# First stage of a two-block transformer kernel: x turned in three parts, modulation pieces reordered around the value unit

**Profiler page.** One profiled execution on the slowest core, in us unless ns is written; L12 is line 12 of the kernel. 1 busy time (PEld: TensorE's weight loads), 2 busy tenths in 40 slices (PEclk: granted clock), 3 DMA queues, 4 the chain that ended last, 5 costly groups with the idle time before them and its releaser, 6 DMA issues.

```text
span 3444.9 us, 47364 instructions
## 1 busy us (share of the span) xinstructions
PE 3207.2 (93%) x20605; PEld 2172.5 (63%) x20609; DVE 1435.6 (42%) x2129; ACT 1059.0 (31%) x1830; POOL 251.2 (7%) x174
## 2 busy tenths in 40 slices
PE   7998999999799999999999988888889999989998
PEld 6886678888334344377668862323238757858886
DVE  4486655565202011256765541111144454453333
ACT  4714532222221211164542231100022454342323
POOL 1100000121000000010000210000002010120000
PEclk9999999999899999999999998999999999999999
DMA  8240024334899998734015549999963111323322
GB/s 227 57 142 22 1 62 111 110 99 146 313 397 361 399 351 344 226 62 141 1 25 162 162 157 411 421 421 421 421 253 93 36 43 50 98 61 95 97 97 68
DMA packets 398464, 616.98 MB, mean 179 GB/s; under 512 B 99663, under 2 KB 289457, under 8 KB 373553
## 3 DMA queue, kind: packets, MB, share of 16 engines
q1 hardware_dynamic: 392576, 597.50, 49.4%
q0 software_dynamic: 5184, 15.79, 1.3%
q10 hardware_dynamic: 496, 0.66, 0.1%
HBM read 606.55 MB, written 7.34 MB: 178 GB/s over the span
## 4 chain that ended last, share of the span: by engine, by line
PE 79%; DMA 10%; DVE 6%; ACT 3%; issue 1%; POOL 1%; DVEq 0%; SPq 0%; ACTq 0%; POOLq 0%
PE ps L625 32%; PE ps L2012 7%; PE ps L2399 5%; PE ps L1224 4%; DMA ring<-in_w_e_up 4%; DMA ring<-in_w_e_down 3%; PE ps L1313 3%; PE ps L2015 3%; PE ps L2048 3%; PE ps L1274 3%; PE ps L679 3%; PE ps L1488 3%; PE ps L646 2%; PE ps L2007 2%; PE ps L2054 2%; PE ps L2044 2%
## 5 line engine op out<-in xcount | busy, mean ns | idle before, releaser
L625 PE MATMUL ps<-xh,wh 128*128 128x512 f32 x1912 | 636.3, 371 | 22.9 <-DVE xl L2245 12.5
L625 PE MATMUL ps<-xh,wl 128*128 128x512 f32 x1912 | 629.1, 367 | 0.0
L625 PE MATMUL ps<-xl,wh 128*128 128x512 f32 x1912 | 628.7, 367 | 0.0
L598 DVE TENSOR_TENSOR wl<-ring,wh 128x1024 fp32r<-128x1024 f32 (+1 forms) x259 | 318.5, 1230 | 302.1 <-ACT wh L589 301.5
L589 ACT ACTIVATE wh<-ring 128x1024 fp32r<-128x1024 f32 (+1 forms) x259 | 272.0, 1050 | 427.9 <-PE ps L625 170.5
L625 PEld LDWEIGHTS ps<-xh,wh 128*128 128x128 f32 x1912 | 329.9, 189 | 102.3 <-issue 21.8
L625 PEld LDWEIGHTS ps<-xh,wl 128*128 128x128 f32 x1912 | 329.2, 189 | 60.8
L625 PEld LDWEIGHTS ps<-xl,wh 128*128 128x128 f32 x1912 | 329.4, 189 | 58.2 <-issue 0.5
L2012 PE MATMUL ps<-ring,arena 128*32 128x512 f32 x1344 | 177.3, 599 | 1.0 <-ACT arena L1763 0.9
L2007 PE MATMUL ps<-ring,arena 128*64 128x512 f32 x704 | 161.5, 600 | 11.7 <-DMA ring<-in_w_e_up 7.9
L755 DVE SCALAR_TENSOR_TENSOR tmp<-ring,cs,tmp 128x512 f32<-128x512 f32 x224 | 167.4, 795 | 1.9
(11 more groups left out here) (321 smaller groups left out, 4638.4 us busy)
## 6 DMA issues: line engine op xcount, KB each, us to landing
ring<-in_w_e_gate SPq DMA_DIRECT2D x87, 1024.0 KB, 14.4
ring<-in_w_e_up SPq DMA_DIRECT2D x85, 1024.0 KB, 14.7
ring<-in_w_e_down SPq DMA_DIRECT2D x85, 1024.0 KB, 15.7
ring<-in_w_in SPq DMA_DIRECT2D x112, 512.0 KB, 4.1
arena<-in_w_e_up SPq DMA_DIRECT2D x43, 1024.0 KB, 12.1
arena<-in_w_e_down SPq DMA_DIRECT2D x43, 1024.0 KB, 14.5
arena<-in_w_e_gate SPq DMA_DIRECT2D x41, 1024.0 KB, 14.1
ring<-in_w_ada SPq DMA_DIRECT2D x80, 512.0 KB, 4.3
```

What stands on the lines that cost most here:

```text
L598: e.tensor_tensor(in_heads(X, u, m.WL[:, o:o + many]), heads_of(X, u, halves.aps[s], many), in_heads(X, u, m.WH[:, o:o + many].bitcast(F32 ...
L625: i = e.matmul(ps[0:M, a:b], w[:, k, 0:M], h[:, k, a:b], start=k == 0 and p == 0, stop=k == 7 and p == 2)
```

**Old kernel.**

| what | before |
|---|---|
| device time, median of 3 | 3450.92 us (3449.02 to 3453.31) |
| profiled execution, its own time | 3446.91 us |
| its span | 3444.9 us |
| granted TensorE clock, mean | 0.982 |
| TensorE (PE) busy | 3207.2 us, 93% |
| VectorE (DVE) busy | 1435.6 us, 42% |
| ScalarE (ACT) busy | 1059.0 us, 31% |
| first multiplication of the value unit | at 30.45 us of the span |
| first VectorE instruction of block 4's modulation | at 46.79 us |

**Computes.**

```python
silu_c = jax.nn.silu(c)
silu_cc = jax.nn.silu(c_ctx)
for l in range(DEPTH):                       # DEPTH = 2, D = 1024
    mod = silu_c @ w_ada[l] + b_ada[l]       # w_ada: (2, 1024, 6144)
    sh1, sc1, gt1, sh2, sc2, gt2 = [m[:, None, :] for m in jnp.split(mod, 6, axis=-1)]
    modc = silu_cc @ w_ada[l] + b_ada[l]
    shc1, scc1, gtc1, shc2, scc2, gtc2 = jnp.split(modc, 6)
    hc = modulate(rmsnorm(xc, g_mix[l]), shc1, scc1)     # h * (1 + scale) + shift
    pc = hc @ w_in[l]
    h = modulate(rmsnorm(x, g_mix[l]), sh1, sc1)
    p = h @ w_in[l]                          # its value columns are "the value unit"
    ...                                      # attention, convolution, merge, experts
```

**Patch.** x is turned in three parts: blocks 0 to 3 ahead of the modulation, of which the first three do the x tokens before ctx has come, then blocks 4 and 5, and blocks 6 and 7 only behind the value unit's blocks 0 and 1, through one held PSUM tile ("late") that ScalarE copies out. Four pieces of half 1 go ahead of the value unit, and the other four behind its blocks 1 and 2. The spreading of the norm's rows (line 987) now comes behind all pieces of half 0. The splitting of the value unit's second weight half moves from behind block 3 to behind block 4's multiply on VectorE, the copy of the second set of parameter columns (line 949) moves from block 3 to block 0, and all eight pieces of half 1 are loaded ahead of the second weight half.

```diff
@@ -413,7 +413,7 @@
                **{(0, k): ADA_L[:, 1024 * (k - 3):1024 * (k - 3) + 1024] for k in range(3, 8)},
                **{(1, k): AR(6144 + 1024 * k, 1024) for k in range(6)},
                **{(1, k): ADA_H[:, 3072 + 1024 * (k - 6):3072 + 1024 * (k - 6) + 1024] for k in (6, 7)}}
-        ORDER = {0: [(0, k) for k in range(5)], 1: [(0, k) for k in range(5, 8)] + [(1, k) for k in range(6)], 2: [(1, 6), (1, 7)]}
+        ORDER = {0: [(0, k) for k in range(5)], 1: [(0, k) for k in range(5, 8)] + [(1, k) for k in range(KD)]}
         PARTS = ((0,), (1,))
 
         def ada_columns(h, k):
@@ -885,6 +885,7 @@
                         enumerate(("qg_a", "kg_a", "qg_b", "kg_b")) for a in (128, 192) for x in (0, 1)]
 
         SUMS = sm[:, 32:38]
+        LATE = {0: 6, 1: 7}
         VALUE = lambda h: KD // len(PARTS) * h
 
         def act_start(e):
@@ -907,15 +908,19 @@
             e.activation(RC, SUMS, ACT.Ln, bias=eps[:, 0:1], scale=1.0 / D).then_inc(*n_ln.up("n0"))
             e.wait_ge(*n_ln.at("n0"))
             e.activation(RC, RC, ACT.Exp, scale=-0.5).then_inc(*n_rs.up("n0", "columns"))
+            act_high(e, WX[0], 0, 0)
+            act_mod(e, 0)
             e.wait_ge(*p_n.at("n0", "rows"))
             e.activation(rst, bank.of["norm", "n0"][:, 0:T0], ACT.Copy).then_inc(*n_rs.up("n0"))
-            act_high(e, WX[0], 0, 0)
-            for part in range(len(PARTS)):
-                act_mod(e, part)
-                for k in range(VALUE(part), VALUE(part + 1)):
-                    act_split_mod(e, 0, k)
-                    if k == 3:
-                        act_high(e, WX[0], 0, 1)
+            for k in range(KD):
+                if k == 4:
+                    act_mod(e, 1)
+                    act_high(e, WX[0], 0, 1)
+                act_split_mod(e, 0, k)
+                if k in LATE:
+                    t = LATE[k]
+                    e.wait_ge(*p_xt.at("st", t))
+                    e.activation(XT[:, t, :], bank.of["late"][:, 0:T0], ACT.Copy).then_inc(*c_st.up("st", "xt", t))
             e.wait_ge(*d_st.at("st", "PT"))
 
         def dve_start(e):
@@ -927,24 +932,28 @@
             e.wait_ge(*d_st.at("st", "cs0"))
             e.tensor_tensor(csv[:, :, 0:2], bank.of["cond"][:, 0:16].rearrange("p (w k) -> p k w", w=2),
                             sm[:, 0:16].rearrange("p (w k) -> p k w", w=2), ALU.mult).then_inc(*d_st.up("st", "cs"))
-            e.wait_ge(*p_pt.at("st", "bias"))
-            e.tensor_copy(PT[:, 0:128], bank.of["bias"][:, 0:128]).then_inc(*d_st.up("st", "bias"))
-            for k in range(KD):
+            for k in range(KD - len(LATE)):
+                if k == 4:
+                    e.wait_ge(*p_pt.at("st", "bias"))
+                    e.tensor_copy(PT[:, 0:128], bank.of["bias"][:, 0:128]).then_inc(*d_st.up("st", "bias"))
                 e.wait_ge(*p_xt.at("st", k))
                 e.tensor_copy(XT[:, k, :], bank.of["xt", k][:, 0:T0]).then_inc(*d_st.up("st", "xt", k))
             dve_low(e, WX[0], 0, 0)
             e.wait_ge(*d_st.at("st", "bias"))
-            e.wait_ge(*d_st.at("st", "xt", KD - 1))
-            e.wait_ge(*n_rs.at("n0"))
+            e.wait_ge(*d_st.at("st", "xt", KD - 1 - len(LATE)))
             for part in range(len(PARTS)):
                 dve_mod(e, part)
+                e.wait_ge(*n_rs.at("n0"))
                 for h in PARTS[part]:
                     e.wait_ge(*d_mod.at("mod", 0, "A", h))
                 dve_split_mod(e, 0, range(VALUE(part), VALUE(part + 1)), dve_between)
 
         def dve_between(e, k):
-            if k == 3:
+            if k in (4, 5):
+                e.wait_ge(*c_st.at("st", "xt", k + 2))
+            if k == 4:
                 dve_low(e, WX[0], 0, 1)
+            if k == 0:
                 e.wait_ge(*p_pt.at("st", "rows"))
                 e.tensor_copy(PT[:, 128:256], bank.of["rows"][:, 0:128]).then_inc(*d_st.up("st", "PT"))
 
@@ -965,20 +974,27 @@
             e.wait_ge(s_c, 16)
             e.wait_ge(s_cond, 32)
             e.transpose(ps[:, 0:16], rows[0:16, 128:256], ident[0:16, 0:16]).then_inc(*p_pt.up("st", "cond"))
-            ps, _ = bank.take("bias", d_st.at("st", "bias"))
+            for k in range(3):
+                bank.take(("xt", k), d_st.at("st", "xt", k))
+            e.wait_ge(s_x, 16)
+            for k in range(3):
+                pe_x_turn(e, k, range(4))
+            e.wait_ge(s_ctx, 16)
+            for k in range(3):
+                pe_x_turn(e, k, range(4, 6))
+            pe_x_take(e, 3)
+            pe_x_turn(e, 3, range(6))
+            e.wait_ge(*d_st.at("st", "cs"))
+            pe_mod(e, 0, range(4))
+            ps, when = bank.take("bias", d_st.at("st", "bias"))
+            for w in when:
+                e.wait_ge(*w)
             e.wait_ge(s_bias, 48)
             e.transpose(ps[:, 0:128], rows[:, 0:128], ident).then_inc(*p_pt.up("st", "bias"))
-            e.wait_ge(s_x, 16)
-            e.wait_ge(s_ctx, 16)
-            for k in range(KD):
-                ps, when = bank.take(("xt", k), d_st.at("st", "xt", k))
-                for w in when:
-                    e.wait_ge(*w)
-                for c in range(6):
-                    i = e.transpose(ps[:, c * 128:(c + 1) * 128], xload[:, c, k * 128:(k + 1) * 128], ident)
-                i.then_inc(*p_xt.up("st", k))
-            e.wait_ge(*d_st.at("st", "cs"))
-            pe_mod(e, 0, range(4))
+            for k in range(4, KD - len(LATE)):
+                pe_x_take(e, k)
+                pe_x_turn(e, k, range(6))
+            pe_mod(e, 0, range(4, KD))
             ps, when = bank.take(("norm", "n0"), n_rs.at("n0"))
             for w in when:
                 e.wait_ge(*w)
@@ -986,19 +1002,40 @@
             for c in range(6):
                 i = e.matmul(ps[:, 128 * c:128 * c + 128], RC[:, c:c + 1].broadcast_to([128, 128]), ident, start=True, stop=True)
             i.then_inc(*p_n.up("n0", "rows"))
-            pe_mod(e, 0, range(4, KD))
+            pe_modt(e, 0)
             ps, when = bank.take("rows", d_st.at("st", "PT"))
             for w in when:
                 e.wait_ge(*w)
             e.wait_ge(s_rows, 16 * len(row_sources))
             e.transpose(ps[:, 0:128], rows[:, 128:256], ident).then_inc(*p_pt.up("st", "rows"))
-            pe_modt(e, 0)
+            pe_mod(e, 1, range(4))
+
+        def pe_x_take(e, k):
+            ps, when = bank.take(("xt", k), d_st.at("st", "xt", k))
+            for w in when:
+                e.wait_ge(*w)
+
+        def pe_x_turn(e, k, chunks, tile=None):
+            ps = bank.of[tile or ("xt", k)]
+            for c in chunks:
+                i = e.transpose(ps[:, c * 128:(c + 1) * 128], xload[:, c, k * 128:(k + 1) * 128], ident)
+            if chunks[-1] == 5:
+                i.then_inc(*p_xt.up("st", k))
 
         def pe_values_behind(e, k):
-            if len(PARTS) > 1 and k < 4:
-                pe_mod(e, 1, range(2 * k, 2 * k + 2))
-                if k == 3:
-                    pe_modt(e, 1)
+            if k == 0:
+                ps, when = bank.hold("late", c_st.at("st", "xt", 7))
+                for w in when:
+                    e.wait_ge(*w)
+                pe_x_turn(e, 6, range(6), "late")
+            if k == 1:
+                e.wait_ge(*c_st.at("st", "xt", 6))
+                pe_x_turn(e, 7, range(6), "late")
+                bank.back("late")
+            if k in (1, 2):
+                pe_mod(e, 1, range(2 * k + 2, 2 * k + 4))
+            if k == 3:
+                pe_modt(e, 1)
```

**Predicted.** TensorE, busy 93% of the span, leaves no later slack. Terms 1.5 + 5.6 - 1.5 + 1.2 = 6.8 us, plus perhaps about 1 us for slowed multiplications, gave 3458.5 us, range 3454.5 to 3462.5.

**Effect.** Change in run time: +0.16%.

| what | before | after |
|---|---|---|
| device time, median of 20 | 3450.51 us (3446.68 to 3456.74) | 3456.65 us (3451.99 to 3459.18) |
| ratio | | 1.0016, 95% interval 1.0009 to 1.0022 |
| profiled execution, its own time | 3446.91 us | 3457.21 us |
| its span | 3444.9 us | 3455.2 us |
| first multiplication of the value unit | 30.45 us | 33.74 us |

The kernel became 0.16% slower, about 5.5 us by the ratio, 6.1 by the medians. Where the stage lost time is read from the chain of waits, which follows the work back from its end, at each step to what released it; here that of the kernel after, from the last piece of half 0 on (start us, us, what held the chain).

A forecast was written before the change was run, and what follows sets the result against it.

The forecast's parts named there:

- ScalarE's order of work: In the value unit, ScalarE waits for x block 6's late turn before shifting block 1; the larger cost, 5.6 us together.
- The pauses: New TensorE idle time before value block 1 and again between blocks 1 and 2: about 2.8 us each, together 5.6.
- The start: The value unit's start, behind the serial chain after half 0's last piece, was estimated 1.5 us later.
- The step that failed: Spreading the norm's rows, 1.60 us, now stands between half 0's last piece and the turned modulation.
- slowed multiplications: Multiplications slowed after the new pauses may add about 1 us to the sum.
- the last two pieces and ScalarE's copy behind block 3: These no longer follow block 3 of the value unit: 1.07 + 0.38, 1.5 us given back.
- its other side: Pieces ahead of the unit keep TensorE fast through block 0, late turns overlap better: +4 us, 3455 us, no change.
- The split of the second weight half: Its low split, 1.23 us, now lies between block 4's multiply and its low part; counted as 1.2 us lost.
- the forecast's sum: For the whole stage: 1.5 + 5.6 - 1.5 + 1.2 = 6.8 us slower.
- nothing later can absorb any of it: Nothing after the stage has slack for the loss, as TensorE is busy 93% of the span.
- Turning x early could not pull the start forward: The value unit's start waits first for half 0's pieces, the last at 24.84 us; that load order is kept.

**Why the prediction was right about the cause and wrong in several of its sizes.**

**Main cause.** The kernel became 0.16% slower (ratio 1.0016), and the main cause is ScalarE's order of work, as the prediction said. ScalarE shifts block 0, then waits for the late turn of x block 6, which TensorE does only behind value block 0; the shift of block 1 stands behind that wait. In the timeline of the changed kernel, VectorE's multiply for block 1 was done at 32.54 us, and its shift began at 37.52:

```profile
31.40 1.14 DVE L1064 SCALAR_TENSOR_TENSOR tmp<-arena,A,tmp 128x512 f32<-128x512 f32 x2
...
36.81 0.81 ACT L923 ACTIVATE arena<-ps 128x768 f32<-128x768 f32 x1 [4.78 <-PE ps L1021]
37.52 1.11 ACT L1048 ACTIVATE xh<-tmp,mod 128x512 fp32r<-128x512 f32 x2
```

ScalarE sat idle 4.78 us (for 4.27 of them that shift was ready behind the copy), and again 5.29 us one block later. The Trainium skill, PSUM — Partial Sum Buffer, section "Engine vs sequencer instructions", says that ScalarE's queue is a strict FIFO; by that rule the ready shift cannot pass the waiting copy, and the trace agrees, as the shift ready at 32.54 us began at 37.52.

With the two copies moved one block later and nothing else, the chain of waits, which had left TensorE twice there, stayed on it, the value unit ended at 61.49 us instead of 68.11, and the ratio to the kernel before was 1.0004 (0.9995 to 1.0013) instead of 1.0016 (1.0009 to 1.0022). The two intervals overlap, so the profiles carry the proof. They also show that the loss lasts: the last of the branch multiplications (line 1488 before) started at 766.2 us in the kernel before, at 773.6 in the changed kernel and at 766.8 with the copies moved, one execution each.

**The pauses were well sized.** Forecast were 2.8 us twice, 5.6 in all; the chain left TensorE for 2.68 us twice, 5.36.

**The start was mis-sized.** The forecast was 1.5 us later; it was 3.29 later (33.74 against 30.45 us), of which 0.23 is the later last piece. The step that failed took the spreading of the norm's rows, which the change puts behind the last piece of half 0, at the 1.60 us that it had taken before. It took 2.93 us as an instruction group and 2.86 us of the chain. The last piece's own multiplications took 1.08 us, where an earlier piece of the same trace took 0.64. The granted clock was 0.50 in the window from 25 to 30 us. Ahead of that TensorE had waited for loads, busy 2.43 of 5 us at a granted clock of 0.88 on average; before the change it had been busy all 5, at 1.00. The Trainium skill, TensorE: Matmul & The Clock Gate, section "What's actually happening", says that the array's clock is gated down to 1.2 GHz when the engine has been idle; the trace agrees, with 0.50 granted behind the stretch with 2.43 us of work in 5. That the waits brought the clock down is the order of events in the traces; no run tests it by itself. The forecast looked for slowed multiplications inside the unit, not in the chain ahead of it. With the rows put ahead of the last pieces, the way from the last piece to the turned modulation fell from 3.74 to 1.15 us.

**Inside the unit, more came back than forecast.** Between the unit's start and block 4's multiply the loss was 2.99 us, where the forecast's terms make 4.1 (5.6 - 1.5), or 5.1 with the 1 us for slowed multiplications. The forecast gave back 1.5 us, for the last two pieces and ScalarE's copy behind block 3. The chain shows larger terms, on both sides:

| term of the chain | before | after | difference |
|---|---|---|---|
| the two pauses | none | 5.36 | +5.36 |
| the late turns themselves | none | 1.96 | +1.96 |
| value block 1 | 2.35 | 3.14 | +0.79 |
| value block 0 | 3.70 | 2.38 | -1.32 |
| pieces of half 1 between the blocks | 4.20 | 1.00 | -3.20 |
| the rest, mainly ScalarE's copy behind block 3 | | | -0.60 |

The forecast left out the late turns (0.67 and 1.29 us). Of the eight pieces it gave back two; but four went ahead of the unit, and two more ran inside the second pause. Value block 0 ran at a granted clock of 0.94 in the window from 30 to 35 us (0.66 before), with TensorE at work on pieces of half 1 until 1.46 us before its start, where it had idled for 4.02 us before:

```profile
30.45 0.36 PE L646 MATMUL ps<-wh,xh 128*128 128x256 f32 x1 [4.02 <-DVE xl L1020]
```

That the pieces are the reason was not tested alone. The forecast had this only as its other side. Block 1 was slowed behind the first pause, as forecast: with the copies moved, it took 2.15 us.

**The split of the second weight half** on VectorE, forecast at 1.2 us, cost 1.13 us there, as said.

**A wait was missed.** The first projection behind the unit began 1.16 us after it instead of at once. The PSUM tile held for the late turns changes which tile comes next in the rotation; the projection got one of the value unit's own and had to await its eviction. With no late turns and no held tile the wait was gone.

**The sum and the time.** The stage lost 8.12 us up to the projection; the forecast's sum was 6.8, and about 1 more for slowed multiplications. That these lie so close is in part luck: the start cost 1.79 us more than forecast and the missed wait 1.16, and against them stand the unit's smaller loss and value blocks 4 to 7, 0.45 us shorter than before, for which the forecast had no term. The time rose by 5.5 us by the ratio, 6.1 by the medians, below the forecast of 7.6 (3458.5 against the 3450.92 us then known). The larger of its chances, 0.57 for slower against 0.40 for the same, went to a larger step than the 0.16% measured. That nothing later can absorb any of it was assumed: the two profiles are 7.4 us apart at 766 us of the span, so the loss lasts far behind the stage, but they are of single executions, whose own times lie 10.3 us apart, the one before at the low end of its kernel's range. Where some 2 us between the stage and the timings go, or whether they are only scatter of the timed executions, stays open.

**The parts that were meant to help.** With all eight blocks turned ahead, and the rest of the change kept, the time was 3448.48 us, ratio 0.9995 (0.9986 to 1.0004), an interval clear of the changed kernel's: without the late turns the loss is gone, and the new order of the pieces is neither gain nor loss that these timings can show. Turning x early could not pull the start forward, because the loads set it: TensorE began on the last piece of half 0 at 24.84 us before, at 25.07 us after, and at 24.82 to 26.35 us in the four kernels made from the changed one.

**What to carry to other kernels.**

When work for later is put between blocks on one engine, look at the engine that takes the result away: its wait, in its own order, holds back whatever stands behind it, and here that took 5.4 us of the chain for two copies of 0.8 us. Put the copy behind the work that the next block needs. And a tile held across a stage shifts the rotation for those that come after; look who is given which tile next.

**What was unexpected of the hardware.**

Work moved behind a wait for loads can take longer there than it did before. The twelve small multiplications that spread the rows took 1.60 us while TensorE was kept busy, and 2.93 us behind a stretch with 2.43 us of work in 5, at a granted clock of 0.50; two more turns in that stretch (busy 2.87 of 5 us) changed nothing. The time at which TensorE could begin on one 512 KB piece, with the same loads queued before it, lay between 24.82 and 26.35 us in single executions of six kernels, a spread of 1.5 us and more than some of the terms of the prediction. Whether it is chance or comes of the kernels' differences is not known.
